# Three edits in a three-layer model kernel: no w rows in the delta rule, expert weights stored by 16 KB rows, router gates computed behind the first one-hot

## The chip, the cores and the metric

The kernel runs on one core of a Trainium2 chip. A core has TensorE (PE; its weight loads are listed as PEld), VectorE (DVE), ScalarE (ACT), GpSimd (POOL) and SyncE (SP, which here issues nearly all DMAs). The metric is the device time of one execution in microseconds, the median of several runs.

## The reference

x is 256 tokens of 1024 values, all float32. First block: RMS norm; a token mixer that adds a gated linear attention (4 heads) and a gated delta rule (8 heads of 128, both directions, chunks of 64 in the reference), and a projection; then a router (4 groups of 8 experts, the best group, its best two experts) and 32 experts of hidden width 256. Second block: two layers, each a mixer (retention with window attention; a Fourier mixer), layer norm, a router of the same form and 32 experts of hidden width 512, layer norm.

Per head and chunk of the delta rule, with decay g and rates beta:

```
unit_lower = strict_lower((k*beta) @ k.T * decay) + I
u = solve(unit_lower, v*beta);  w = solve(unit_lower, k*beta*exp(g))
v_new = u - w @ state
o = (q*exp(g)) @ state + attn @ v_new
state = exp(g_last)*state + (k*exp(g_last-g)).T @ v_new
```

An expert computes `(silu(x @ w_gate) * (x @ w_up)) @ w_down`; a token's output is the sum of its two experts weighted by the gates.

## The kernel before, in words

One program, stage after stage; each stage has a program for each engine, and a barrier ends it.

**Delta rule** (`stage_gdn`, L1027). The 256 tokens are two tiles j of 128, which serve as chunks of 128; d is the direction. Two heads (a = 0, 1) go through one iteration, four iterations in all. An iteration multiplies the inverse `XT` (the inverse of unit_lower, turned) with the scaled values and keys: u (L1315) and w (L1317, both copied out by ACT, L1140 and L1141). The state is k-tail times u of the first chunk (L1325, copied by DVE at L1208). Then w times state (L1335), q times state (L1338), DVE's subtraction (L1215) and scaling (L1219), and the output sums (L1328, L1347, DVE at L1227). Between them stand the steps of the next pair's inverse: turned k and v (L1250), inner products and update of 32-blocks (L1261 to L1275, DVE at L1187, L1195, L1196), outer product and update (L1285, L1294, ACT at L1117, L1123). The scaled copies of k and v are made by ACT for head 0 (12 operations, L1111) and by DVE for head 1 (3 operations, L1180). GpSimd first clears XT (L1092) and spreads the inverted blocks (L1100). The order on each engine is written out by hand.

**Output and router** (`stage_out_route`, L1545), three times: once in the first block ("one") and once in each later layer ("l"). After the logits DVE runs a strict sequence of small operations (`Order`: each waits for the one before): best group, the others masked, best expert, masked, second best (L1710 to L1745); TensorE counts each token's place in its expert's list (L1629) and then runs products whose result nobody reads (`keep_busy`, L180); DVE computes the gates (L1748 to L1756), places and counts (L1760 to L1762).

**Experts** (`stage_packed`, L1852). An expert takes up to 64 tokens (`CAP`); experts go in 16 pairs, which share the array, 64 columns each. One-hot matrices (L2072, DVE) gather the tokens by a product (L1937, L1938); gate, up (L1956) and down (L1982) follow; the result is multiplied by the gate, split in two parts and scattered by products (L1966, L1967). Weights come in chunks of 2 MB (16 KB a partition) through a ring of 8 places ("one") or 11; SP issues chunk i when the chunk that held its place is used (L1831). A pair has 3 chunks in "one" and 6 in the wide layers. There a chunk is one expert's matrix (`whole`, L1806) for 14 of the 16 pairs: rows of 16 KB, and a product waits for both experts' chunks (L1948, L1950). For the first and last pair, and in "one", a chunk holds both experts' part, as two rows of 8 KB a partition. DVE does `overflow` (L2090) behind the first one-hot; if an expert had over 64 tokens, `stage_general` adds the rest.

## Time and profile before

| | us |
|---|---|
| median of 3 runs | 1875.26 (1873.71 to 1881.07) |
| the profiled execution | 1875.66 |
| its span, first to last instruction | 1873.8 |
| TensorE busy | 1764.7 (94%) |
| VectorE busy | 693.8 (37%) |
| ScalarE busy | 394.9 (21%) |

A time of the profile is counted from the first instruction. A busy TensorE is not TensorE at its peak: its instructions overlap, and their ends are modelled. The stages named below lie at 349.8 to 414.2 (delta rule), 414.2 to 481.3 (mixing, output and router "one"), 481.3 to 725.8 (narrow experts), 904.6 to 1341.5 and 1420.0 to 1856.3 (wide experts).

### The profile page before, as it was taken

The page shows a single profiled execution, that of the slowest core. Times are in us where ns is not written, and L with a number is a line of the kernel's source. Part 1 is how long each engine was busy: PE and PEld are TensorE (multiplying, and loading weights), DVE is VectorE, ACT ScalarE, POOL GpSimd, SP SyncE. Part 2 cuts the span into 40 slices and gives each one's busy share as a digit, 9 for nine tenths or more (in the row PEclk, how much of TensorE's full clock was granted, in tenths as well). Part 3 has the DMA queues.
Part 4 walks back from the last instruction along what each step waited for, and adds up shares of the span by engine and source line. Part 5 has one row for each costly group of instructions (what it writes and reads, how often), then busy time and mean ns, then how long its engine had stood idle before and what let it go on. Part 6 is the DMA issues. An engine that isn't in the chain of part 4 may idle for free. (4 is left out here: it accounts for less than half of the span.)

```text
span 1873.8 us, 21089 instructions
## 1 busy us (share of the span) xinstructions
PE 1764.7 (94%) x8722; PEld 919.3 (49%) x8722; DVE 693.8 (37%) x1440; ACT 394.9 (21%) x689; POOL 62.9 (3%) x66
## 2 busy tenths in 40 slices
PE   7999999998999997999999999999799999999995
PEld 6885445674555554565444344434364443444342
DVE  3558774562433434444322222212433222222124
ACT  2421332341222122231211111111122111111111
POOL 0000000600000000210000000000000000000000
PEclk9999999999999998999999999999999999999998
DMA  5343332018599991926799999999698999999995
GB/s 208 136 157 147 135 135 50 1 52 348 238 412 420 412 409 42 347 92 268 331 428 429 428 428 429 430 430 426 270 425 340 428 429 428 430 429 429 429 426 219
DMA packets 74532, 583.26 MB, mean 311 GB/s; under 512 B 19323, under 2 KB 21499, under 8 KB 31421
## 3 DMA queue, kind: packets, MB, share of 16 engines
q1 hardware_dynamic: 69677, 580.20, 74.9%
q10 hardware_dynamic: 4752, 1.61, 0.4%
q8 instruction: 75, 1.23, 0.3%
q14 instruction: 28, 0.23, 0.0%
HBM read 578.61 MB, written 3.15 MB: 310 GB/s over the span
## 5 line engine op out<-in xcount | busy, mean ns | idle before, releaser
L1956 PE MATMUL gate_ps_l<-pool,hT 128*64 128x512 f32 x576 | 156.5, 605 | 10.9 <-DMA pool<-in_expert_w_gate 5.6
L1956 PE MATMUL up_ps_l<-pool,hT 128*64 128x512 f32 x576 | 141.7, 595 | 8.8 <-DMA pool<-in_expert_w_up 7.5
L1982 PE MATMUL y_ps_l<-pool,hidden_l 128*64 128x512 f32 x576 | 145.4, 595 | 4.2 <-DMA pool<-in_expert_w_down 2.7
L389 PE MATMUL proj_ps<-pool,hT 128*128 128x512 f32 x320 | 138.3, 592 | 0.0
L2122 DVE SCALAR_TENSOR_TENSOR y_low_l<-y_ps_l,slot_gate_l,y_high_l 128x512 fp32r<-128x512 f32 x64 | 47.9, 751 | 193.6 <-ACT y_high_l L2063 193.6
L381 PE MATMUL proj_ps<-hT,pool 128*128 128x256 f32 x512 | 111.9, 380 | 0.0
L381 PEld LDWEIGHTS proj_ps<-hT,pool 128*128 128x128 f32 x512 | 96.9, 190 | 14.8 <-issue 1.8
L2112 DVE TENSOR_TENSOR hidden_l<-hidden_l,up_ps_l 128x512 f32<-128x512 f32 x32 | 22.0, 687 | 209.2 <-PE up_ps_l L1956 209.2
L1956 PEld LDWEIGHTS gate_ps_l<-pool,hT 128*64 128x64 f32 x576 | 50.7, 140 | 98.5 <-issue 98.5
L389 PEld LDWEIGHTS proj_ps<-pool,hT 128*128 128x128 f32 x320 | 60.8, 190 | 74.4 <-issue 74.1
L1956 PE MATMUL gate_ps_l<-gate_room,hT 128*64 128x512 f32 x224 | 86.0, 624 | 2.6 <-DMA gate_room<-in_expert_w_gate 2.6
L2063 ACT ACTIVATE y_high_l<-y_ps_l,slot_gate_l 128x512 fp32r<-128x512 f32 x64 | 44.0, 687 | 205.5 <-PE y_ps_l L1982 205.0
L1956 PEld LDWEIGHTS up_ps_l<-pool,hT 128*64 128x64 f32 x576 | 45.5, 137 | 85.0 <-issue 85.0
L1982 PEld LDWEIGHTS y_ps_l<-pool,hidden_l 128*64 128x64 f32 x576 | 46.5, 137 | 79.0 <-issue 69.6
L2048 ACT ACTIVATE hidden_l<-gate_ps_l 128x512 f32<-128x512 f32 x32 | 34.8, 1088 | 219.2 <-PE turn_ps_l L2000 219.2
L2087 DVE SCALAR_TENSOR_TENSOR x<-x,gather_ps_l 128x512 f32<-128x512 f32 x64 | 42.5, 684 | 97.3 <-PE gather_ps_l L1967 97.3
L2040 ACT ACTIVATE hT<-gather_ps_l 128x512 f32<-128x512 f32 x64 | 38.3, 598 | 163.8 <-PE gather_ps_l L1938 163.8
L1937 PE MATMUL gather_ps_l<-onehot_l,h_high_l 128*128 128x256 f32 (+1 forms) x288 | 70.5, 285 | 1.6 <-DVE onehot_l L2072 1.6
L1956 PE MATMUL up_ps_l<-store,hT 128*64 128x512 f32 x224 | 70.8, 595 | 0.0
L1938 PE MATMUL gather_ps_l<-onehot_l,h_low_l 128*128 128x256 f32 (+1 forms) x288 | 69.2, 281 | 0.0
L1956 PE MATMUL up_ps_l<-gate_room,hT 128*64 128x512 f32 x160 | 63.7, 595 | 1.3 <-DMA gate_room<-in_expert_w_up 1.3
L1982 PE MATMUL y_ps_l<-gate_room,hidden_l 128*64 128x512 f32 x160 | 60.3, 595 | 0.2 <-ACT hidden_l L2053 0.2
(549 smaller groups left out, 2837.8 us busy)
## 6 DMA issues: line engine op xcount, KB each, us to landing
pool<-in_expert_w_up SPq DMA_DIRECT2D x36, 2048.0 KB, 30.9
pool<-in_expert_w_down SPq DMA_DIRECT2D x36, 2048.0 KB, 29.6
pool<-in_expert_w_gate SPq DMA_DIRECT2D x36, 2048.0 KB, 31.0
pool<-in_w_in_blocks SPq DMA_DIRECT2D x18, 2048.0 KB, 8.0
gate_room<-in_expert_w_gate SPq DMA_DIRECT2D x14, 2048.0 KB, 26.6
store<-in_expert_w_up SPq DMA_DIRECT2D x14, 2048.0 KB, 22.3
pool<-in_moe_w_gate SPq DMA_DIRECT2D x12, 2048.0 KB, 12.5
pool<-in_moe_w_up SPq DMA_DIRECT2D x12, 2048.0 KB, 12.0
```

What stands on the lines that cost most here:

```text
L381: last = mm(pp[:, n % 2, m * T:(m + 1) * T], wbuf[n % 2][:, c, m * P:(m + 1) * P], k.hT[:, c, :], start=(c == 0), stop=(c == KC - 1))
L389: last = mm(pp[:, n % 2, j * W:(j + 1) * W], k.hT[:, c, j * P:(j + 1) * P], wbuf[n % 2][:, c, :], start=(c == 0), stop=(c == KC - 1))
L1937: mm(at, k.h_high[:, j, c], moving, start=(j == 0), stop=False)
L1938: last = mm(at, k.h_low[:, j, c], moving, start=False, stop=(j == NJ - 1))
L1956: last = mm(out[e * CAP:(e + 1) * CAP, 0:H], xg(part * r + c)[:, 0, at:at + CAP], ex.weights(i, e, c), start=(part + c == 0), stop=(part = ...
L1982: last = mm(Y[e * CAP:(e + 1) * CAP, n], hidT[:, part * r + c, e * CAP:(e + 1) * CAP], ex.weights(i, e, c)[:, n * W:(n + 1) * W], start=(p ...
L2040: nc.scalar.activation(xg(n * per[b], per[b])[:, :, 0:width], got, ACT.Copy).then_inc(s_xg, 1)
L2048: nc.scalar.activation(hid[:].rearrange("p (c n) -> p n c", c=HT), G[:, 0:H].rearrange("p (n c) -> p n c", c=HT), ACT.Silu).then_inc(s_sg, 1)
L2063: nc.scalar.activation(yh[:, n], Y[:, n], ACT.Copy, scale=slot_gate[:, 0:1]).then_inc(s_yh, 1)
L2087: nc.vector.scalar_tensor_tensor(out=xs, in0=xs, scalar=1.0 if p else alpha, in1=scatter_bank[o], op0=ALU.mult, op1=ALU.add).then_inc(s_ad ...
L2112: nc.vector.tensor_tensor(hidden, hidden, Up[:, 0:H].rearrange("p (n c) -> p c n", c=HT), ALU.mult).then_inc(s_hid, 1)
L2122: nc.vector.scalar_tensor_tensor(out=yl[:, n], in0=Y[:, n], scalar=slot_gate[:, 0:1], in1=yh[:, n].bitcast(F32), op0=ALU.mult, op1=ALU.sub ...
```

## The change

Delta rule: w is not formed. The state is multiplied by k itself (not scaled, not through the inverse), DVE forms `rest` = v*beta - beta*exp(g)*(k @ state) in `rest_of`, and the inverse is applied to it: v_new = inverse @ rest, copied out by ACT. u is formed for the first chunk alone. ACT makes the scaled copies of both heads, 6 operations each. XT has two sets, cleared by GpSimd at the start. The outer steps of the next pair are issued head by head between the links of the chain. The attention's squares get places of their own.

Experts: the host stores every chunk as 128 rows of 16 KB that hold both experts' part (`chunks`); `whole` is gone, and every product waits for its own chunk alone. `stage_general` reads the same layout.

Router: masking takes one fused operation for two or three; counts are a product of their own ahead of the places; slots count from 1, which saves the subtraction; the gates move into `gates_and_overflow` behind the first one-hot, with the wait for ACT's exponentials; after the places TensorE runs one product of 256 columns instead of two of 512.

```diff
-    out["slot"] = np.tile(np.arange(CAP, dtype=np.float32), (P, 1))
+    out["slot"] = np.tile(np.arange(1, CAP + 1, dtype=np.float32), (P, 1))
     return np.ascontiguousarray(np.concatenate([out[k] for k in TABLE], 1))
...
-                    nc.gpsimd.memset(XT[a][:], 0.0).then_inc(s_zero[a], 1)
+                    for n in range(2):
+                        nc.gpsimd.memset(XTF[n][a][:], 0.0).then_inc(s_id[a], 1)
...
                 def scaled(it):
-                    act.wait_ge(s_turned[0], it + 1)
-                    h = it * HP
-                    for dst, half, f in ((kbg2, 0, k.beg), (ktl2, 0, k.et), (vb2, 1, k.beta)):
+                    for a, h in heads(it):
+                        act.wait_ge(s_turned[a], it + 1)
                         for d, j in units():
-                            nc.scalar.activation(dst[it % 2][0][:, d, j], TB[0][:, half, j], ACT.Copy,
-                                                 scale=f[:, d, j, h:h + 1]).then_inc(s_nb[0], 1)
-
+                            nc.scalar.activation(vb2[it % 2][a][:, d, j], TB[a][:, 1, j], ACT.Copy,
+                                                 scale=k.beta[:, d, j, h:h + 1]).then_inc(s_nb[a], 1)
                         for d in range(2):
-                            nc.scalar.activation(XT[a][HALF[d], d, :, HALF[1 - d]], by_tile(L[a][HALF[d], 1]),
-                                                 ACT.Copy).then_inc(s_x1[a], 1)
+                            nc.scalar.activation(ktl2[it % 2][a][:, d], TB[a][:, 0, d], ACT.Copy,
+                                                 scale=k.et[:, d, d, h:h + 1]).then_inc(s_nb[a], 1)
...
+                def new_out(it):
+                    for a in A:
+                        act.wait_ge(s_vn[a], it + 1)
+                        nc.scalar.activation(vn[a][:], M2[a][:, 1], ACT.Copy).then_inc(s_vns[a], 1)
...
-                        nc.scalar.activation(us[a][:], M1[a][:], ACT.Copy).then_inc(s_uws[a], 1)
-                        nc.scalar.activation(wT[a][:], M2[a][:], ACT.Copy).then_inc(s_uws[a], 1)
-                    if it + 1 < NI:
+                        act.wait_ge(s_u[a], it + 1)
+                        nc.scalar.activation(us[a][:], M1[a][:, 0], ACT.Copy).then_inc(s_us[a], 1)
...
+                        outer_out(it + 1, 0)
+                    new_out(it)
+                    if more:
+                        outer_inverse(it + 1, 0)
+                        outer_out(it + 1, 1)
+                        outer_inverse(it + 1, 1)
...
-                def scaled(it, n):
-                    h = it * HP + 1
-                    dst, half, f = ((kbg2, 0, k.beg), (ktl2, 0, k.et), (vb2, 1, k.beta))[n]
-                    dve.wait_ge(s_turned[1], it + 1)
-                    tt(dst[it % 2][1][:], bc(TB[1][:, half], 1, 2), bc(f[:, :, :, h], 3, P),
-                       ALU.mult).then_inc(s_nb[1], 1)
...
+                def rest_of(it, a):
+                    h = it * HP + a
+                    dve.wait_ge(s_ks[a], it + 1)
+                    for d in range(2):
+                        nc.vector.scalar_tensor_tensor(
+                            out=rest[a][:, d], in0=M2[a][:, 1, d], scalar=k.nbeg[:, d, 1 - d, h:h + 1],
+                            in1=vb2[it % 2][a][:, d, 1 - d], op0=ALU.mult, op1=ALU.add).then_inc(s_rest[a], 1)
+                    for d in range(2):
+                        j = 1 - d
+                        tt(qs[a][:, j], M2[a][:, 0, d], k.eg[:, d, j, h:h + 1].broadcast_to([P, P]),
+                           ALU.mult).then_inc(s_rest[a], 1)
...
                         nc.vector.tensor_copy(S[a][:], M2[a][:, 0]).then_inc(s_s[a], 1)
                     if more:
-                        scaled(it + 1, 0)
-                        inner_inverse(it + 1)
+                        inner_inverse(it + 1, 0)
                     for a in A:
-                        dve.wait_ge(s_ws[a], it + 1)
-                        for d in range(2):
-                            tt(vn[a][:, d], us[a][:, d, 1 - d], M2[a][:, 1, d], ALU.subtract).then_inc(s_vn[a], 1)
+                        rest_of(it, a)
+                    if more:
+                        inner_inverse(it + 1, 1)
                     for a, h in heads(it):
-                        for d in range(2):
-                            j = 1 - d
-                            tt(qs[a][:, j], M2[a][:, 0, d], k.eg[:, d, j, h:h + 1].broadcast_to([P, P]),
-                               ALU.mult).then_inc(s_eg[a], 1)
-                    if more:
-                        scaled(it + 1, 1)
-                        scaled(it + 1, 2)
-                    for a, h in heads(it):
-                        dve.wait_ge(s_eg[a], 2 * it + 2)
+                        dve.wait_ge(s_rest[a], 4 * it + 4)
                         dve.wait_ge(s_o[a], it + 1)
-                        tt(k.ob[:, :, h * GDN_D:(h + 1) * GDN_D], qs[a][:], M1[a][:, 0], ALU.add).then_inc(s_hd[a], 1)
-                    if more:
-                        for a in A:
-                            dve.wait_ge(s_hd[a], it + 1)
...
-                        for d, j in units():
-                            mm(M1[a][:, d, j], XT[a][:, d, j], vb[a][:, d, j], start=True, stop=True)
-                        for d, j in units():
-                            last = mm(M2[a][:, d, j], kbg[a][:, d, j], XT[a][:, d, j], start=True, stop=True)
-                        last.then_inc(s_uw[a], 1)
+                        for d in range(2):
+                            last = mm(M1[a][:, 0, d], XT[a][:, d, d], vb[a][:, d, d], start=True, stop=True)
+                        last.then_inc(s_u[a], 1)
                     if more:
                         turned(it + 1)
                         inner(it + 1)
+                    for a in A:
+                        pe.wait_ge(s_us[a], it + 1)
+                        for d in range(2):
+                            last = mm(M2[a][:, 0, d], ktl[a][:, d], us[a][:, d], start=True, stop=True)
+                        last.then_inc(s_kv[a], 1)
                     for a, h in heads(it):
-                        pe.wait_ge(s_uws[a], 2 * it + 2)
                         for d in range(2):
-                            last = mm(M2[a][:, 0, d], ktl[a][:, d, d], us[a][:, d, d], start=True, stop=True)
-                        last.then_inc(s_kv[a], 1)
-                        for d in range(2):
-                            mm(M1[a][:, 0, d], k.aT[:, h, d, d], us[a][:, d, d], start=(d == 0), stop=False,
+                            mm(M1[a][:, 1, d], k.aT[:, h, d, d], us[a][:, d], start=(d == 0), stop=False,
                                skip_group_check=True)
                     if more:
                         inner_update(it + 1)
                     for a, h in heads(it):
                         pe.wait_ge(s_s[a], it + 1)
+                        for to, g in ((1, GDN_H + h), (0, h)):
+                            for d in range(2):
+                                j = 1 - d
+                                last = mm(M2[a][:, to, d], k.conv[:, g, j * P:(j + 1) * P], S[a][:, d],
+                                          start=True, stop=True)
+                        last.then_inc(s_ks[a], 1)
+                    if more:
+                        outer(it + 1, 0)
+                    for a in A:
+                        pe.wait_ge(s_rest[a], 4 * it + 4)
                         for d in range(2):
-                            mm(M2[a][:, 1, d], wT[a][:, d, 1 - d], S[a][:, d], start=True, stop=True)
+                            last = mm(M2[a][:, 1, d], XT[a][:, d, 1 - d], rest[a][:, d], start=True, stop=True)
+                        last.then_inc(s_vn[a], 1)
+                    if more:
+                        outer_update(it + 1, 0)
+                        outer(it + 1, 1)
+                    for a, h in heads(it):
+                        pe.wait_ge(s_vns[a], it + 1)
                         for d in range(2):
-                            j = 1 - d
-                            last = mm(M2[a][:, 0, d], k.conv[:, h, j * P:(j + 1) * P], S[a][:, d],
-                                      start=True, stop=True)
-                        last.then_inc(s_ws[a], 1)
-                    if more:
-                        outer(it + 1)
-                        outer_update(it + 1)
-                    for a, h in heads(it):
-                        pe.wait_ge(s_vn[a], 2 * it + 2)
-                        for d in range(2):
-                            last = mm(M1[a][:, 0, 1 - d], k.aT[:, h, d, 1 - d], vn[a][:, d], start=False, stop=True,
+                            last = mm(M1[a][:, 1, 1 - d], k.aT[:, h, d, 1 - d], vn[a][:, d], start=False, stop=True,
                                       skip_group_check=True)
                         last.then_inc(s_o[a], 1)
+                    if more:
+                        outer_update(it + 1, 1)
...
-                for j in range(NJ + 1):
-                    for i in range(min(j + 1, NJ)):
+                for i in range(NJ):
+                    last = nc.tensor.matmul(counts, ones, sel[:, i], start=(i == 0), stop=(i == NJ - 1))
+                last.then_inc(s_count, 1)
+                for j in range(NJ):
+                    for i in range(j + 1):
                         t = before if i == j else ones
-                        last = nc.tensor.matmul(pp[:, j], t, sel[:, i], start=(i == 0), stop=(i == min(j, NJ - 1)))
+                        last = nc.tensor.matmul(pp[:, j], t, sel[:, i], start=(i == 0), stop=(i == j))
                 last.then_inc(s_pos, 1)
-                keep_busy(k, tp[:, 0], 2)
+                ident = k.table("ident")
+                nc.tensor.matmul(tp[:, 0, 0:2 * P], ident, bc(ident, 1, 2), start=True, stop=True)
...
-                o(ts(gs, gs, -1.0, BIG, ALU.add, ALU.mult))
-                for j in range(NJ):
-                    f = fine[:, j].rearrange("p (g e) -> p g e", g=NG)
-                    o(tt(f, f, bc(gs[:, j], 2, EPG), ALU.add))
+                by_group = fine.rearrange("p j (g e) -> p j g e", g=NG)
+                o(stt(out=by_group, in0=bc(eq[:], 3, EPG), scalar=-BIG, in1=by_group, op0=ALU.mult, op1=ALU.add))
                 first_max(fine, NE, rank[:, NG:], m[:, 1], s1[:])
-                o(ts(s2, s1[:], -BIG, None, ALU.mult))
-                o(tt(fine, fine, s2, ALU.add))
+                o(stt(out=fine, in0=s1[:], scalar=-BIG, in1=fine, op0=ALU.mult, op1=ALU.add))
                 first_max(fine, NE, rank[:, NG:], m[:, 2], s2)
                 tt(sel[:], s1[:], s2, ALU.add).then_inc(s_sel, 1)
                 tt(m[:, 3], m[:, 2], m[:, 1], ALU.subtract).then_inc(s_d, 1)
...
                 dve.wait_ge(s_sel, 1)
+                dve.wait_ge(s_count, 1)
+                o(nc.vector.tensor_reduce(k.count[:], counts, AX.X, ALU.max))
                 dve.wait_ge(s_pos, 1)
-                pl = k.place[:, :, 0:NE]
-                o(stt(out=pl, in0=pp[:, 0:NJ], scalar=1.0, in1=sel[:], op0=ALU.add, op1=ALU.mult))
-                o(ts(pl, pl, -1.0, None, ALU.add))
-                o(nc.vector.tensor_reduce(k.count[:], pp[:, NJ], AX.X, ALU.max))
+                o(stt(out=k.place[:, :, 0:NE], in0=pp[:], scalar=1.0, in1=sel[:], op0=ALU.add, op1=ALU.mult))
...
-    def whole(self, p):
-
-        return self.parts == 2 and 0 < p < NE // 2 - 1
...
-            if self.whole(pair):
-                sp.dma_start(self.places[i % room].rearrange("p (c n) -> p c n", c=2 * r),
-                             self.views[what][:, 2 * pair + part]).then_inc(self.s_landed[i % room], 16)
-            else:
-                sp.dma_start(self.places[i % room].rearrange("p (e c n) -> p e c n", e=2, c=r),
-                             self.views[what][:, 2 * pair:2 * pair + 2, part * r:(part + 1) * r]).then_inc(
-                                 self.s_landed[i % room], 16)
+            sp.dma_start(self.places[i % room], self.dram[what][pair, part]).then_inc(self.s_landed[i % room], 16)
...
-                    steps = ex.steps(p)
+                    steps = ex.parts
                     r = KC // steps
                     b, q = ex.batch_of[p]
                     for part in range(steps):
                         i = p * CP + what * ex.parts + part
                         pe.wait_ge(*ex.landed(i))
-                        if ex.whole(p):
-                            pe.wait_ge(*ex.landed(i + 1))
...
-                def overflow():
+                def gates_and_overflow():
                     order = Order(dve, k.order["dve"])
...
+                    s1, s2, (m, ge) = k.over, k.gates[:, :, 0:NE], k.chosen
+                    tt = nc.vector.tensor_tensor
+                    dve.wait_ge(k.s_gate_exps, 2)
+                    order(nc.vector.tensor_reduce(m[:, 4], ge[:], AX.X, ALU.add))
+                    order(nc.vector.tensor_scalar(m[:, 5], m[:, 3], 1.0, None, ALU.add))
+                    order(tt(m[:, 5], m[:, 5], m[:, 4], ALU.mult))
+                    order(nc.vector.reciprocal(m[:, 5], m[:, 5]))
+                    order(tt(m[:, 6], m[:, 5], m[:, 3], ALU.mult))
+                    order(tt(s1[:], s1[:], bc(m[:, 5], 2, NE), ALU.mult))
+                    order(tt(s2, s2, bc(m[:, 6], 2, NE), ALU.mult))
+                    order(tt(s2, s1[:], s2, ALU.add))
...
+    def chunks(w):
+
+        per = CHUNK // (2 * w.shape[-1])
+        rows = w.shape[-2] // P
+        w = w.reshape(w.shape[:-3] + (NE // 2, 2, P, rows // per, per, w.shape[-1]))
+        n = w.ndim - 6
+        w = w.transpose(tuple(range(n)) + tuple(n + i for i in (0, 3, 2, 1, 4, 5)))
+        return np.ascontiguousarray(w.reshape(w.shape[:n + 3] + (CHUNK,)))
```

## Rows read from the trace of the kernel before

**Rows 1.** The page, part 2: GB/s moved in 40 slices of the span.

```profile
GB/s 208 136 157 147 135 135 50 1 52 348 238 412 420 412 409 42 347 92 268 331 428 429 428 428 429 430 430 426 270 425 340 428 429 428 430 429 429 429 426 219
```

**Rows 2.** Three stages: length, busy us by engine, clock, DMA share, GB/s.

```profile
349.83:414.20 64.37, 58.79 (x776) 52.12 (x776) 37.80 (x114) 32.12 (x106) 12.00 (x18) 1.00 0.01 2
...
481.33:725.80 244.47, 242.01 (x1592) 137.65 (x1592) 91.46 (x163) 57.66 (x96) 0.00 (x0) 1.00 0.87 355
...
904.61:1341.50 436.89, 419.58 (x2048) 176.75 (x2048) 98.85 (x172) 68.49 (x97) 0.00 (x0) 0.99 0.96 409
```

**Rows 3.** PE timeline, second wide layer: start, us, instruction, [idle before].

```profile
1799.20 1.12 PE L1956 MATMUL gate_ps_l<-gate_room,hT 128*64 128x512 f32 x2 [2.58 <-DMA gate_room<-in_expert_w_gate]
```

**Rows 4.** Busy time in stretches of the expert layers and before first releases.

```profile
500.00:600.00 100.00, 99.94 (x674) 56.39 (x671) 39.60 (x69) 21.04 (x35) 0.00 (x0) 1.00 1.00 414
950.00:1130.00 180.00, 179.13 (x875) 72.96 (x874) 44.66 (x77) 28.32 (x40) 0.00 (x0) 1.00 1.01 429
...
1421.60:1427.90 6.30, 6.30 (x42) 3.83 (x43) 0.09 (x1) 1.19 (x2) 0.00 (x0) 1.00 0.00 0
```

**Rows 5.** Timeline, delta rule: two iterations' starts, the last iteration, its end.

```profile
389.42 1.13 PE L1315 MATMUL gdn_u_ps<-pool 128*128 128x128 f32 x8 [0.79 <-DVE pool L1227]
...
404.01 1.13 PE L1315 MATMUL gdn_u_ps<-pool 128*128 128x128 f32 x8 [0.80 <-DVE pool L1227]
...
404.98 1.06 PE L1317 MATMUL gdn_w_ps<-pool 128*128 128x128 f32 x8
...
405.87 1.06 PE L1315 MATMUL gdn_u_ps<-pool 128*128 128x128 f32 x8
...
413.18 0.74 DVE L1227 TENSOR_TENSOR pool<-pool,gdn_u_ps 128x256 f32<-128x256 f32 x2
```

**Rows 6.** Groups of one iteration (389.40 to 403.99): busy us, mean ns.

```profile
L1196 DVE TENSOR_TENSOR pool<-pool,gdn_level_ps 64x256 f32<-64x256 f32 x4 | 1.7, 413 | 0.0
...
L1215 DVE TENSOR_TENSOR pool<-pool,gdn_w_ps 128x128 f32<-128x128 f32 x4 | 0.9, 282 | 0.0
...
L1180 DVE TENSOR_TENSOR pool<-gdn_turn_ps,beta_exp_g 128x512 f32<-128x512 f32 x1 | 0.7, 680 | 0.0
```

**Rows 7.** Timeline at the start of the delta rule.

```profile
349.82 0.99 POOL L1092 MEMSET pool<- 128x512 f32 x2 [1.28 <-POOLq L792]
...
352.57 0.55 PEld L1261 LDWEIGHTS gdn_level_ps<-pool,store 64*64 64x64 f32 x16 [0.76 <-POOL pool L1100]
```

**Rows 8.** Timeline of the router of the second wide layer.

```profile
1410.93 5.40 PE L180 MATMUL turned_ps_l<-tables 128*128 128x512 f32 x12
...
1412.78 0.42 DVE L1740 TENSOR_TENSOR logits_l<-logits_l,eq_l 128x32 f32<-128x32 f32 x2
...
1416.57 1.30 PE L1629 MATMUL place_ps_l<-sel_l,router_tables_l 128*128 128x32 f32 x10 [0.24 <-DVE sel_l L1745]
...
1417.70 1.96 PE L180 MATMUL turned_ps_l<-tables 128*128 128x512 f32 x4
...
1419.96 0.42 DVE L2072 TENSOR_TENSOR onehot_l<-tables,place 128x256 fp32r<-128x256 f32 x1 [0.79 <-PEq L1583]
```

**Rows 9.** Last pair of the second wide layer, PE's timeline.

```profile
1836.31 7.09 PE L1956 MATMUL up_ps_l<-pool,hT 128*64 128x512 f32 x32
...
1849.13 3.60 PE L1982 MATMUL y_ps_l<-gate_room,hidden_l 128*64 128x512 f32 x16
```

**Rows 10.** Busy time in and after a wait of 1.7 and of 2.5 us.

```profile
1165.40:1167.10 1.70, 0.08 (x2) 0.12 (x4) 0.95 (x2) 0.69 (x1) 0.00 (x0) 1.00 0.97 414
1167.10:1171.00 3.90, 3.90 (x20) 1.58 (x22) 0.13 (x1) 0.00 (x0) 0.00 (x0) 1.00 1.01 433
...
1799.10:1803.00 3.90, 3.80 (x10) 1.29 (x12) 0.00 (x0) 0.00 (x0) 0.00 (x0) 0.56 1.01 433
```

**Rows 11.** Its last two chunks: issue ns, issue times, us to landing.

```profile
L1836 SPq DMA_DIRECT2D gate_room<-in_expert_w_down x1: 7336/7336/7336, 1813.7 to 1813.7; - x1
...
DMA to landing us min/median/max: 34.5/36.4/38.2
```

More of the change, by code:

```diff
@@ L307, in stage_project @@
     small = [P, 2, NJ, GDN_H]
-    k.g, k.gcum, k.eg, k.et, k.beta, k.nbeta, k.beg = (k.sb(n, small) for n in (
-        "g", "g_cum", "exp_g_cum", "exp_g_tail", "beta", "minus_beta", "beta_exp_g"))
+    k.g, k.gcum, k.eg, k.et, k.beta, k.nbeta, k.nbeg = (k.sb(n, small) for n in (
+        "g", "g_cum", "exp_g_cum", "exp_g_tail", "beta", "minus_beta", "minus_beta_exp_g"))
     k.base = k.sb("block_inverse", [P, 2, 2 * NJ, GDN_H, BS])
@@ L1958, in hidden @@
                                           stop=(part == steps - 1 and c == r - 1))
-                                if ex.whole(p) and c == r - 1 and e == 0:
-                                    last.then_inc(ex.s_used, 1)
                         last.then_inc(ex.s_used, 1)
@@ L1984, in down @@
                                           start=(part + c == 0), stop=ends)
-                                if ex.whole(p) and ends and n == 1 and e == 0:
-                                    last.then_inc(ex.s_used, 1)
                             if ends and n == 0:
@@ L2098, in _ @@
                 onehot(0)
-                overflow()
+                gates_and_overflow()
                 dve.wait_ge(s_pm, 1)
@@ L2915, in lay_out @@
         "router_b": np.ascontiguousarray(np.concatenate([a["router_coarse_b_2"], a["router_fine_b_2"]], 1)),
-        "expert_w_gate": a["expert_w_gate_2"], "expert_w_up": a["expert_w_up_2"],
-        "expert_w_down": a["expert_w_down_2"],
+        **{f"expert_w_{n}": chunks(a[f"expert_w_{n}_2"]) for n in ("gate", "up", "down")},
         "ln1_gain": a["ln1_gain_2"], "ln1_bias": a["ln1_bias_2"],
```

205 lines of the change are left out of this document (94 added, 111 removed).

## The prediction

> **What bounds the kernel now.** I read the bandwidth line of the page first, then the busy time by stage, then the timeline around each stage's first and last wait. The page's chain of waits is no help here: its pieces begin at 1858.67, so it explains the last 15 us alone. The bandwidth line shows two kinds of stretch: near 430 GB/s in the two wide expert layers (from slice 20 on), and low values before and between [rows 1]. By stage [rows 2]: the delta rule takes 64.37 us with 2 GB/s, so only its engines count; the narrow expert layer has TensorE busy 242.01 of 244.47 us, so TensorE sets its end and faster weights cannot; a wide layer has TensorE busy 419.58 of 436.89 us at 409 GB/s. In the wide layers TensorE does wait for chunks in the second half, 2.58 us at the worst place shown [rows 3]. Between the filling of the ring and the first release the transfers stand still: 0 GB/s for 6.3 us before the second wide layer's first release [rows 4]. From there they run back to back (429 GB/s), so the layer's last chunk lands a fixed time after its first product. Hence a microsecond saved anywhere before that product is a microsecond off the end, and one saved in the middle of a wide layer is worth nothing.
>
> **Delta rule.** An iteration is one period of 14.59 us (389.42 to 404.01; four starts that far apart), and from the last start to the last sum it is 413.92 - 404.01 = 9.91 us [rows 5].
> Products: a head has 18 full-size ones before (4 for u, 4 for w, 2 for the state, 2 and 2 for the output, 2 with w, 2 with q) and 14 after (2 for u, 2 state, 2 and 2 output, 2 with k, 2 with q, 2 for the new values). For two heads that is 36 - 28 = 8 fewer. Each is 2 instructions, and 8 instructions start within 0.89 us (404.98 to 405.87 [rows 5]), so 8 x 0.22 = 1.78 us.
> Waits removed: TensorE stood 0.80 us before u for the sums at L1227 [rows 5]; these were queued behind VectorE's two scalings of 0.68 each [rows 6], which go to ScalarE. ScalarE takes 6 scalings of the second head, drops 6 of the first head's 12, and drops w's two copies for two of half the width: it has no more to do than before, and lies off the path until its last copies.
> Waits added: v_new needs the new `rest`, and behind it on VectorE stands the second head's inner inverse. Between the first head's k and q products and the second head's outer product VectorE has 8 operations of 0.23 (0.9 / 4 at L1215, the nearest row) and one inner inverse (two additions of 1.7 / 4 = 0.43 as at L1196 and two of half the width, 1.3 by estimate) [rows 6], 3.1 us; TensorE has 8 products and two groups of small ones there, 2.5 us by estimate. So it waits 0.6. At the end u of the second head waits for two copies of ScalarE behind the last outer update, 0.4 by estimate (one operation of VectorE of that size takes 0.28 [rows 6]). Sum: 14.59 - 1.78 - 0.80 + 1.0 = 13.0, a gain of 1.6 in each of 3 periods, 4.8. Ends: 0 if the longer serial chain (state, k product, rest, new values, copy, output) sets the period as it is; 3.0 if VectorE hides all of it.
> Start: GpSimd clears four blocks instead of two (0.99 for two) ahead of the spread blocks, and TensorE already waits there for GpSimd (0.76) [rows 7]: +1.0, at the least 0.
> Tail: u and w were 32 instructions, now 8 (-2.68); the extra link (two products 0.44, drain and a copy on ScalarE 0.7, an estimate from 0.28 for half the width) costs +1.1: -1.5, between 0 and -2.5.
> Delta rule: -4.8 + 1.0 - 1.5 = **-5.3** (0 to -9.5). No transfer is needed in it; the loads of the next stage start as it ends and move with it.
>
> **Router, three times.** In the selection five small operations become two fused ones; the two at L1740 alone took 0.42 [rows 8], so the five some 1.1 and the two 0.5: 0.6 by estimate. But TensorE's fill of 12 instructions holds it until 1410.93 + 12 x 0.43 = 1416.1, and the places started at 1416.57 [rows 8]: only 0.45 of it counts.
> From the places to the one-hot it is 1419.96 - 1416.57 = 3.39 now. The releaser is TensorE's sequencer at the stage's end: the fill of four (1417.70 + 1.96 = 1419.66) ends 0.30 before the one-hot starts [rows 8]. After: two instructions of half the width, 1.13 + 2 x 0.21 + 0.25 + 0.30 = 2.1. VectorE's gates (eight operations between the selection and the places) are gone from there, and its last one, the place, ends 1.30 + 0.05 + 0.23 = 1.6 after the start, so TensorE stays the later. Gain 3.39 - 2.1 + 0.45 = 1.73 each, 3 x 1.73 = **-5.2** (-4.4 to -6.2; VectorE as the last with the 0.79 it shows now gives 1.4 each).
> The gates stand behind the first one-hot instead, with the wait for ScalarE's exponentials; queued behind them are the overflow flags and the first gated one-hot, some 2 us later than now relative to it. TensorE reads that only after the gathers and the first gate product (two parts of 3.6 us [rows 9]): hidden. Without that cover it would cost 2 each. No transfer moves with them, and no other queue is passed.
>
> **Expert weights.** Bytes, chunks, ring and issues on SP stay (96 per wide layer, 48 in the narrow one). In the narrow layer 16 KB rows may raise the rate from 414 to 429 GB/s [rows 4]; TensorE sets its end, so 0. In the wide layers 14 of 16 pairs had 16 KB rows already; what changes there is that each product waits for one chunk. That moves waits inside a stretch that the transfers set: 0, except at the end. There TensorE came out of its last wait at 1799.20 (2.58 late, then slow [rows 3, 10]) and ran without a wait to the end, so that its last part started at 1849.13, 0.9 after the chunk had landed at 1813.7 + 34.5 = 1848.2 [rows 9, 11]. After, it starts as the chunk lands, if the step before is done: the second up chunk lands two chunks ahead, some 9.7 earlier, at 1838.5; product 3.5, then the 2.2 between up's end (1836.31 + 7.09 = 1843.40) and down's start (3.5 before 1849.13), first part of down 3.5: 1847.7, just in time. So -0.9. The last pair's six chunks take 2.097 MB / 429 = 4.89 instead of up to 2.097 / 414 = 5.07 each: -0.4 of at most 1.1. Together -1.3 a layer, **-2.6** (0 to -4).
> The down products now take both column halves row by row, so the first half is ready 1.8 us later; the copies behind it are read after the next gate product (7 us): hidden.
> The Trainium skill, page "DMA: Bandwidth & Descriptors", section "Why small descriptors are slow (HBM only)", speaks against the 0.4: joining descriptors pays only up to 256 B, so 8 KB and 16 KB rows should move alike. The trace does not agree fully (414 and 429 GB/s). By the page the sum would be 0.8 less.
>
> Nothing for the rest: one-hot slots counted from 1, minus beta in place of beta, own places for the attention's squares are the same instructions on other data, and the general path of the experts has no instruction in the profile.
>
> **Sum.** -5.3 - 5.2 - 2.6 = -13.1. The profiled execution took 1875.66 us (span 1873.8 and 1.9 around it), 0.4 over the median of 1875.26. So 1862.6, or 1862.2 against the median: I say 1862.
>
> **Rivals.**
> (a) The delta rule gives nothing: the longer chain within an iteration sets the period. For it: six links from engine to engine in a row instead of five; against it: the only long wait in the row of u is the 0.80 for VectorE [rows 5], and VectorE loses more than the chain adds to it. Route and experts 7.8, start and tail 0.5: 1875.3 - 8.3 = 1867 (1866 to 1868).
> (b) More: VectorE hides all waits (3.0 a period), and each route gains 2.1: 9.5 + 6.2 + 4 = 19.7, 1856.
> (c) Slower: TensorE's clock. The fill behind the places is cut, and in the wide layers each part now waits by itself, about 4.9 - 3.5 = 1.4 us six times a pair instead of up to 2.6 three times. After the 2.5 us wait the granted clock was 0.56, near 1.2 GHz, for 3.9 us; after a wait of 1.7 us it stayed 1.00 [rows 10]. If the many short waits pulled it down and it stayed there, a part would take 7.0 instead of 3.5 and, over 4.9, cost 2.1 each; from 7 parts on (13.1 / 2.1 = 6.2) the kernel is slower than now. Through the last pair of both layers, 12 parts: 1862 + 25 = 1887. The rows speak against it: shorter waits were harmless.
> The Trainium skill, page "TensorE: Matmul & The Clock Gate", section "HAM oscillation — how this bites in real kernels", tells of a loop with a DMA wait in every tile that falls to the low clock each time. That is (c); the trace bears it out for the 2.5 us wait and not for the 1.7 us one.
> (d) The chunks bring nothing and the clock stays: 1865. I count it in the forecast's own range.
>
> **Chances.** Forecast (1858 to 1866) 0.62, (a) 0.22, (b) 0.12, (c) 0.04. Half a per cent is 9.4 us, about what a measurement of this kernel can tell from no change. Faster by more, under 1865.9: the forecast, (b) and a tenth of (a), 0.76; within: the rest of (a), 0.20; slower 0.04. The range 1856 to 1868 holds the forecast, most of (a) and half of (b).
>
> **What would show it.** Starts of u (4 instructions a head) 13.0 apart, not 14.6; the wait of 0.80 before u gone; waits of TensorE for L1172-like operations of VectorE (`rest`) near 0.5. First one-hot 2.1 after the places' start, not 3.39, in all three routes. In the wide layers no clock under 0.9, waits under 1.5 us, and the last part of down starting within 0.2 of its chunk. The narrow layer's 244.5 us unchanged. Wrong would be: periods still above 14, a low clock in the wide layers' second half, or a narrow layer that got shorter.

## The result, and the profile after

The changed kernel takes 1873.59 us (median of 20 runs, 1865.15 to 1876.84), the kernel before in the same rounds 1877.55. The ratio is 0.9978, 95% interval 0.9968 to 0.9987: 4 us faster, where 13 were forecast. The profiled execution took 1873.66 (span 1871.8).

First the busy time by stage, to read against [rows 2, 4]: delta rule, the narrow layer's middle, the second wide layer ([rows 2] has the first one, 436.89 us), and 6.8 us behind the second router (columns: stretch, length, busy us of PE, PEld, DVE, ACT, POOL with the number of instructions, granted clock, DMA share, GB/s).

```profile
350.71:410.33 59.62, 55.30 (x712) 46.35 (x713) 31.59 (x102) 30.06 (x107) 12.96 (x20) 1.00 0.01 2
...
500.00:600.00 100.00, 99.96 (x667) 57.87 (x662) 38.59 (x68) 22.34 (x39) 0.00 (x0) 1.00 0.99 417
...
1417.48:1854.10 436.62, 418.97 (x2048) 171.06 (x2048) 99.75 (x180) 68.47 (x97) 0.00 (x0) 1.00 0.96 409
899.80:906.60 6.80, 6.80 (x28) 5.11 (x29) 1.33 (x6) 1.19 (x2) 0.00 (x0) 0.51 0.00 0
```

The delta rule lost 4.8 us, a wide layer is about as long as it was, and the last row is new: TensorE busy all the time at half clock (0.51, about 1.2 GHz). The delta rule's timeline answers to [rows 5]:

```profile
388.07 1.47 PE L1317 MATMUL gdn_u_ps<-pool 128*128 128x128 f32 x8
...
401.14 1.47 PE L1317 MATMUL gdn_u_ps<-pool 128*128 128x128 f32 x8
...
409.20 0.81 DVE L1231 TENSOR_TENSOR pool<-pool,gdn_u_ps 128x256 f32<-128x256 f32 x2 [1.67 <-PE gdn_u_ps L1354]
```

The period is 401.14 - 388.07 = 13.07, and no wait stands before u any more. Then the second router, to read against [rows 8], and the gathers and first gate product behind it:

```profile
895.91 0.53 PE L1638 MATMUL logit_ps_l<-sel_l,router_tables_l 128*128 128x32 f32 x4
896.27 0.83 PE L1643 MATMUL place_ps_l<-sel_l,router_tables_l 128*128 128x32 f32 x6
896.94 0.68 PE L1646 MATMUL turned_ps_l<-tables 128*128 128x256 f32 x2
...
897.92 0.42 DVE L2045 TENSOR_TENSOR onehot_l<-tables,place 128x256 fp32r<-128x256 f32 x1 [0.48 <-PEq L1594]
898.40 0.33 PE L1918 MATMUL gather_ps_l<-onehot_l,h_high_l 128*128 128x128 f32 x1 [0.78 <-DVE onehot_l L2045]
...
899.57 0.28 PE L1918 MATMUL gather_ps_l<-onehot_l,h_high_l 128*128 128x128 f32 x1
899.68 0.38 PE L1919 MATMUL gather_ps_l<-onehot_l,h_low_l 128*128 128x128 f32 x1
...
904.26 4.76 PE L1935 MATMUL gate_ps_l<-first_room,hT 128*64 128x512 f32 x16
```

The one-hot starts 2.0 after the first count product (2.1 was forecast). But 1.3 us into the gathers an instruction takes 0.38, then 0.42, for 0.28: the clock has fallen, the gathers start every 0.21 us for every 0.11, and the first gate part takes 4.76 for 3.65. The first release (the end of the first product that frees the place of a chunk, so that the next transfer can start) comes 11.14 us after the one-hot; before it was 912.5 - 904.61 = 7.89.

The ledger: each number is a difference of two start times (or an end) in the timeline of its kernel. "Alone" is the kernel before with that part only, "before 2" and "after 2" are second profiles. Fill is TensorE's products that nobody reads. With the router's edit the count products stand 0.36 us ahead of the places; a row that ends at the places includes them.

| stretch, us | before | before 2 | delta alone | router alone | chunks alone | after | after 2 |
|---|---|---|---|---|---|---|---|
| delta rule, first turn to mixer's fill | 64.38 | 64.39 | 59.58 | 64.37 | 64.38 | 59.58 | 59.59 |
| from there to the first places | 63.70 | 62.63 | 64.76 | 64.06 | 63.52 | 64.73 | 64.84 |
| router 2, places to one-hot | 3.40 | 3.40 | 3.39 | 1.65 | 3.39 | 1.65 | 1.64 |
| one-hot to first release | 7.89 | 7.89 | 7.90 | 11.14 | 7.90 | 11.14 | 11.14 |
| first release to last product | 424.95 | 425.00 | 425.11 | 426.20 | 423.71 | 425.00 | 425.18 |
| out product to places of router 3 | 43.30 | 44.57 | 44.57 | 43.25 | 46.25 | 44.93 | 46.63 |
| router 3, one-hot to first release | 7.90 | 11.20 | 11.19 | 11.16 | 7.89 | 7.89 | 7.90 |
| first release to last product | 424.87 | 424.89 | 424.79 | 426.47 | 423.85 | 425.14 | 425.14 |

Wherever the stretch behind a one-hot is 3.3 longer, the clock is low for 6.8 us in it.

### The profile page after: what moved, and what is told of

It reads as the page before. It is cut to its first block and busy times, and to the rows that moved or that the text cites. A ratio compares the mean times of both kernels' runs of the same rounds, so it can differ in the third digit from the quotient of the medians.

```text
span 1871.8 us, 20896 instructions
## 1 busy us (share of the span) xinstructions
PE 1761.8 (94%) x8652; PEld 905.1 (48%) x8652; DVE 685.3 (37%) x1416; ACT 392.6 (21%) x689; POOL 63.6 (3%) x68
## 5 line engine op out<-in xcount | busy, mean ns | idle before, releaser
L1935 PE MATMUL up_ps_l<-pool,hT 128*64 128x512 f32 x576 | 129.2, 596 | 9.9 <-DMA pool<-in_expert_w_up 9.9
L1935 PE MATMUL gate_ps_l<-pool,hT 128*64 128x512 f32 x576 | 128.5, 594 | 5.5 <-DMA pool<-in_expert_w_gate 5.2
L1957 PE MATMUL y_ps_l<-pool,hidden_l 128*64 128x512 f32 x576 | 129.2, 596 | 3.6 <-ACT hidden_l L2026 2.4
L1935 PEld LDWEIGHTS gate_ps_l<-pool,hT 128*64 128x64 f32 x576 | 40.6, 137 | 90.5 <-issue 77.1
L1935 PEld LDWEIGHTS up_ps_l<-pool,hT 128*64 128x64 f32 x576 | 39.2, 137 | 90.2 <-issue 72.5
L1957 PEld LDWEIGHTS y_ps_l<-pool,hidden_l 128*64 128x64 f32 x576 | 39.3, 137 | 83.9 <-issue 70.9
L1918 PEld LDWEIGHTS gather_ps_l<-onehot_l,h_high_l 128*128 128x128 f32 x288 | 56.3, 195 | 4.6 <-DVE onehot_l L2045 2.4
L1603 PE MATMUL out_ps_l<-store,hT 128*128 128x512 f32 x128 | 55.7, 593 | 2.4 <-PEq L2698 1.3
L1919 PEld LDWEIGHTS gather_ps_l<-onehot_l,h_low_l 128*128 128x128 f32 x288 | 56.5, 196 | 0.6
L1935 PE MATMUL gate_ps_l<-gate_room,hT 128*64 128x512 f32 x224 | 50.5, 594 | 5.2 <-DMA gate_room<-in_expert_w_gate 5.1
```

Of the source, the lines that this page charges most:

```text
L1603: last = nc.tensor.matmul(y[:, j, n, :], k.hT[:, c, j * P:(j + 1) * P], w_out[:, c, n * W:(n + 1) * W], start=(c == 0), stop=(c == KC - 1))
L1918: mm(at, k.h_high[:, j, c], moving, start=(j == 0), stop=False)
L1919: last = mm(at, k.h_low[:, j, c], moving, start=False, stop=(j == NJ - 1))
L1935: last = mm(out[e * CAP:(e + 1) * CAP, 0:H], xg(part * r + c)[:, 0, at:at + CAP], ex.weights(i, e, c), start=(part + c == 0), stop=(part = ...
L1957: last = mm(Y[e * CAP:(e + 1) * CAP, n], hidT[:, part * r + c, e * CAP:(e + 1) * CAP], ex.weights(i, e, c)[:, n * W:(n + 1) * W], start=(p ...
```

## The experiments

**One part at a time.** Each kernel is the one before with the edits of one part, and the last is the changed kernel unaltered.

```diff
+ delta_alone:  only the edits of the mixer and the delta rule
+ router_alone: only masking, counts, slots from 1, gates behind the one-hot, shorter fill
+ chunks_alone: only chunks(), load(), weights(), and the waits for one chunk
```

> The kernel before with the delta rule's part of the change alone. Theory 1 (every step saves what the traces show, and stretches of low TensorE clock in places where TensorE sets the time take it back): starts of u 13.07 apart, the stage 4.7 shorter; the time 4.7 lower, ratio 0.9975, give or take one or two stretches of low clock (1.7 us of TensorE's work each). Theory 2 (the new chunks make the wide layers longer and eat the gain): the same 4.7, and no low clock that the kernel before does not have.

> The kernel before with the router's part alone. Theory 1: first one-hot 1.8 earlier in each of the three routers, 5.3 in all, but where the clock falls to half in the gathers behind a router (3.4 us of lost work there in the changed kernel) that router is no gain: between 0 and 5.3 lower, ratio 0.9972 to 1.000, and the trace shows the low clock at about 905 or 1420 when it is near 1.000. Theory 2: 5.3 lower in full, 0.9972.

> The kernel before with the expert weights' new layout and waits alone. Theory 1: from the first release to the end of a wide layer 428.6 as in both kernels, the four stretches of low clock behind waits of 2.6 us gone, which cost nothing; time within 1 us, ratio 0.9995 to 1.0005. Theory 2: 4 to 8 us longer, ratio 1.002 to 1.004, the chunks landing further apart than 4.89.

> The changed kernel once more, unaltered. Theory 1: the same stages to 0.1 us wherever the clock is full, and the difference to the first profile is the stretches of low clock alone, which need not lie where they lay; ratio 0.998. If the change itself causes them, they stand at 898 and 1408 again; if they come and go from one execution to the next, some of them are gone and the time is lower by 1.7 to 3.4 for each. Theory 2: the ledger of the stages as before, no stage moved by over 0.3.

Measured: 0.9986 (0.9976 to 0.9996), 1.0009 (0.9998 to 1.0019), 1.0000 (0.9987 to 1.0013) and 0.9977 (0.9965 to 0.9989). Alone, the router's part saves nothing: it has 1.75 less from the places to the one-hot three times, and two stretches of low clock cost 3.3 us each. The two stretches in its profile:

```profile
900.40:907.20 6.80, 6.80 (x29) 5.28 (x30) 1.37 (x7) 1.19 (x2) 0.00 (x0) 0.51 0.00 0
1418.30:1425.10 6.80, 6.80 (x32) 5.17 (x33) 1.72 (x8) 1.19 (x2) 0.00 (x0) 0.56 0.02 10
```

The chunks alone shorten each wide layer by 1.2 and 1.0, and theory 2 falls with that. Their time does not resolve these 2.3 us (1.0000, give or take 0.13%). What theory 1 had not expected: with the router's edit alone the wide layers are 1.2 and 1.6 longer, and in the whole change the chunks' gain is gone.

**The fill.** Is the cut fill what lets the clock fall? One kernel puts the old fill back; two add fill at the head of the expert stage, where TensorE waits for the one-hot (the second of them drops the fill ahead of it); the fourth is the kernel before again.

```diff
  fill_back, behind the places:
-                nc.tensor.matmul(tp[:, 0, 0:2 * P], ident, bc(ident, 1, 2), start=True, stop=True)
+                keep_busy(k, tp[:, 0], 2)
  fill_behind_256, ahead of the first gather:
+                nc.tensor.matmul(TP[:, 0:2 * P], ident, bc(ident, 1, 2), start=True, stop=True)
                 gather(0, 0, groups[0])
  fill_behind_512: no fill behind the places, and there
+                keep_busy(k, TP[:], 1)
```

> The changed kernel with the old fill behind the places (four instructions of 512 columns for two of 256), nothing else. Theory 1 (the cut fill is what lets TensorE's clock fall in the gathers of the second router): the one-hots 1.2 later in each router, 3.6 in all, but the gathers of the second router at full clock, from the one-hot to the first gate product 4.20 for 6.34 and the first part 3.7 for 4.8, 3.3 back; the time within 2 us of the changed kernel, ratio to the kernel before 0.9965 to 0.9985. Theory 2 (low clock falls where it does by the run's timing, whatever the fill): the second router still has it, and the time is 3.6 higher, ratio 0.9995 to 1.000.

> The changed kernel with two more instructions of 256 columns that nobody reads, at the head of the expert stage on TensorE, where it waits for the one-hot anyway. Theory 1: the one-hot where it is now, the first gather 0 to 0.2 later, and if so little fill is enough, the gathers of the second router at full clock and in the third router more often than not: 3.3 to 6.6 lower than the changed kernel, ratio to the kernel before 0.9942 to 0.996. If it is not enough: as the changed kernel, 0.998. Theory 2: 0.998, with the low clock at the second router as before.

> The changed kernel without any fill between the places and the end of the stage, and two instructions of 512 columns at the head of the expert stage instead. Theory 1: the end of the stage 0.3 earlier, so the one-hot up to 0.3 earlier; the fill of 0.86 then holds the first gather to about where it is now or 0.3 later; the gathers at full clock: 3 to 6 lower than the changed kernel, ratio to the kernel before 0.9945 to 0.9965. Theory 2: 0.998, with the low clock at the second router.

> The kernel before once more, unaltered, for a second profile. Theory 1: no low clock in the gathers of the second router (one-hot to first gate product 4.20 again). In the third router the first profile had none, but the delta rule alone and the chunks alone, with the old fill, had one: so it may have one here, and then the first profile stood some 3 us low for its kernel. Theory 2: the low clock behind the second router shows here too.

Measured: 0.9976 (0.9966 to 0.9987), 0.995 (0.9932 to 0.9968), 0.9959 (0.9946 to 0.9972); the last, one execution, 1881.63. With 256 columns behind, TensorE idles 0.30 where it idled 0.78, and both stretches from one-hot to first gate product run at full clock:

```profile
897.71 0.67 PE L1965 MATMUL turn_ps_l<-tables 128*128 128x256 f32 x2 [0.30 <-PEq L1594]
898.19 0.33 PE L1918 MATMUL gather_ps_l<-onehot_l,h_high_l 128*128 128x128 f32 x1
```

```profile
897.71:906.60 8.89, 8.89 (x56) 5.55 (x58) 2.97 (x14) 1.20 (x2) 0.00 (x0) 1.00 0.02 9
1413.94:1422.80 8.86, 8.86 (x56) 5.55 (x58) 2.98 (x14) 1.20 (x2) 0.00 (x0) 1.00 0.01 2
```

But with the old fill put back the clock fell all the same, 2.7 us into the gathers, and the kernel before fell behind its third router, which its first profile does not show:

```profile
899.80:906.60 6.80, 6.80 (x21) 3.06 (x22) 0.18 (x1) 0.60 (x1) 0.00 (x0) 0.50 0.00 0
```

```profile
1425.80:1432.60 6.80, 6.80 (x23) 3.48 (x24) 0.00 (x0) 0.65 (x2) 0.00 (x0) 0.50 0.00 0
```

So neither theory held whole, and four more runs followed: the fill behind the one-hot with the router's part alone and with the kernel before, and second profiles of the two kernels in question.

```diff
  router_fill_behind, before_fill_behind, each on its own kernel:
+                nc.tensor.matmul(TP[:, 0:2 * P], ident, bc(ident, 1, 2), start=True, stop=True)
                 gather(0, 0, groups[0])
```

> The router's part alone, with two more instructions of 256 columns behind the one-hot. Theory 1 (the cut fill makes the fall of the clock likely, the router's own saving is real): the gathers of the second and third router at full clock, 3.3 to 6.6 lower than the router alone, ratio to the kernel before 0.996 to 0.9985. Theory 2 (low clock falls where it likes): as the router alone, 1.000 to 1.001.

> The kernel before with the same two instructions behind the one-hot and nothing else. Theory 1: of its four profiles in which router and fill are as before, none has low clock in the gathers of the second router and two have it in the third (3.3 us); if the fill prevents that, 1.6 lower on average, ratio 0.9985 to 1.000. Theory 2: with low clock as likely in any gather as in any other, the fill changes nothing: 1.000, and the low clock turns up in the gathers.

> The changed kernel with the old fill behind the places, a second profile. Theory 1: the second router's gathers at full clock here (one-hot to first gate product 4.20), as in the four profiles of the old fill with the old router; the first profile's fall was one of the rarer ones. Theory 2: the fall stands there again, or in the third router.

> The changed kernel with 256 columns of fill behind the one-hot, a second profile. Theory 1: the gathers of both later routers at full clock again (one-hot to first gate product 4.20 and from there to the first release 3.7). Theory 2: a fall in one of the two.

Measured: 0.9976 (0.9965 to 0.9987) for the router's part, which alone had 1.0009; 0.9987 (0.9976 to 0.9998) for the kernel before. The old fill put back fell in the same place again:

```profile
902.40:909.20 6.80, 6.80 (x23) 3.24 (x24) 0.05 (x1) 0.60 (x1) 0.00 (x0) 0.53 0.00 0
```

The count over all profiles so far, of low clock in the gathers behind the second router: old router 0 of 5 (one of them with fill behind the one-hot); new router with the cut fill 3 of 3, with the old fill 2 of 2; with fill behind the one-hot 0 of 4. Behind the third: old router 2 of 4, new router 1 of 5, fill behind 0 of 5 (the kernel before with it among them). So the low clock takes back what the router saves: the fill behind the one-hot returned 0.33% to the router alone, about two falls of 3.3 us. How much of the router's saving reaches the time is less sure. With that fill in both kernels the medians are 1873.90 with the router's part and 1875.11 without, their intervals overlap, and the part's wide layers are 1.3 and 0.9 us longer in the trace. The cut fill as such is not the cause of the fall: with the old fill it came too. It goes with the new router's sequence behind the second router, but the same sequence stands in the third router, where it fell in 1 of 5; what decides stays open.

**Where the chunks' gain went.** From the landing times, 66 chunks of a wide layer take 323.5 to 324.0 us in every kernel without the router's edit and 324.4 to 325.0 in every one with it. By destination, median in the middle of the layers: chunks into the pool and the store land 4.89 to 4.90 us apart in both; those into `gate_room` and `first_room` 4.85 and 4.84 before, 4.89 after. These two are allocated behind two small tiles of the router that were local to its stage before; they begin 96 bytes further on for it. Theory 3, formed on that: the place of a chunk in on-chip memory sets its rate; theory 4: something else in the router's edit does.

```diff
  after_placed_back: the rooms where they were
-        k.chosen = k.sb("chosen_max", [P, 8, NJ]), k.sb("group_exps", [P, NJ, NG])
         k.first_room = k.sb("first_room", [P, CHUNK])
+        k.chosen = k.sb("chosen_max", [P, 8, NJ]), k.sb("group_exps", [P, NJ, NG])
  fill_behind_placed: fill_behind_256, chosen and count ahead of pool; gates, place, over behind first_room
```

> The changed kernel with its two new small tiles allocated behind the rooms, so that the rooms begin at 150272 and 183040 as in the kernel before; the same instructions. Theory 3: chunks into the rooms 4.842 apart again, those into pool and store 4.895; each wide layer from the first release to its end 1.1 shorter, some 424; ratio to the kernel before 0.9965 for 0.9978. Theory 4: rooms at 4.895, 425.1, ratio 0.998.

> The changed kernel with the fill behind the one-hot, and the small tiles allocated elsewhere so that pool, store and the two rooms each begin at a multiple of 256 bytes; the same instructions. Theory 3 (the place of a chunk in on-chip memory sets its rate): all chunks of the wide layers land 4.84 apart for 4.895, 85 of them 4.5 sooner in each layer, as TensorE waits some 13 us in all there; 9 lower than with the fill alone, ratio to the kernel before 0.990 (0.988 to 0.992). Theory 4 (something else of the router's edit slows the transfers, and place has no part): 4.895 as it is, ratio 0.995.

Measured: 0.9967 (0.9955 to 0.9978) and 0.9936 (0.9922 to 0.995). With the rooms back, chunks into them land 4.84 apart again, and the wide layers are 1.2 and 1.0 shorter than in the changed kernel, the size expected. First the changed kernel, from first release to last product, then that one:

```profile
909.06:1334.06 425.00, 409.48 (x1992) 164.59 (x1988) 93.97 (x161) 66.58 (x94) 0.00 (x0) 1.00 0.99 420
1425.37:1850.51 425.14, 409.54 (x1992) 164.64 (x1988) 94.05 (x161) 66.59 (x94) 0.00 (x0) 1.00 0.99 420
```

```profile
906.18:1330.01 423.83, 409.03 (x1992) 164.82 (x1988) 94.03 (x161) 66.61 (x94) 0.00 (x0) 1.00 0.99 421
1421.54:1845.70 424.16, 409.37 (x1992) 164.63 (x1988) 94.13 (x161) 66.58 (x94) 0.00 (x0) 1.00 0.99 421
```

With all four regions on multiples of 256 bytes:

```profile
904.93:1327.23 422.30, 408.92 (x1992) 164.88 (x1988) 94.02 (x161) 66.60 (x94) 0.00 (x0) 1.00 0.99 423
1417.61:1839.79 422.18, 409.06 (x1992) 164.88 (x1988) 94.11 (x161) 66.58 (x94) 0.00 (x0) 1.00 0.99 423
```

Each layer is 2.7 to 3.0 shorter (4.5 was expected: the chunks land 4.85 to 4.86 apart by the median, not 4.84). The ratio of 0.9936 lies between the two theories' 0.990 and 0.995, so the time alone does not decide; the landing times and the layers' lengths do, for theory 3 in its direction. Why the last 0.01 to 0.02 a chunk is missing stays open, and so does what other places than these would do. This kernel takes 1863.74 us (median of 6 runs), 12.9 below the 1876.67 of the kernel before in its rounds, and beats both.

## Why the prediction was wrong

Three steps of the prediction failed: that a microsecond saved ahead of a wide layer's first product is one off the end (the gathers between took 3.25 us more), that the stage behind the delta rule moves with it (it got 1.0 longer), and that nothing but the row's length acts on the transfers' rate in the wide layers (-2.6 was forecast for both layers, +0.3 came).

- **Delta rule, -5.3 forecast, -4.8 measured.** Period 13.07 (13.0 said); start +0.9 (u 362.05 - 350.75 = 11.30 after the first turn for 10.38; +1.0 said); tail 410.33 - 401.14 = 9.19 for 10.23, so -1.0 where -1.5 was said. Rival (a) is out. But "move with it" failed: the next stage is 0.4 to 2.5 us longer in the eight profiles with this edit so far (64.5 to 64.8 from the mixer's fill to the first places) than in the six without (62.4 to 64.1). The load of the output norm's gain is issued 16.5 us after the mixer's fill in all of them, behind five weight chunks, but lands 39.6 to 39.9 after it with the edit and 38.7 to 39.4 without. VectorE waits for it, and TensorE for VectorE (4.30 us in the changed kernel for 3.62). First the kernel before, then the changed one:

```profile
453.47 1.28 DVE L1702 SCALAR_TENSOR_TENSOR gate_room<-x,rstd_one,gain_one 128x1024 f32<-128x1024 f32 x1 [6.08 <-DMA gain_one<-in_norm_w]
454.81 1.97 PE L1600 MATMUL turned_ps_one<-tables,gate_room 128*128 128x128 f32 x8 [3.62 <-DVE gate_room L1702]
```

```profile
450.24 1.28 DVE L1717 SCALAR_TENSOR_TENSOR gate_room<-x,rstd_one,gain_one 128x1024 f32<-128x1024 f32 x1 [6.76 <-DMA gain_one<-in_norm_w]
451.58 1.21 PE L1611 MATMUL turned_ps_one<-tables,gate_room 128*128 128x128 f32 x8 [4.30 <-DVE gate_room L1717]
```

  That is 0.7 of the 1.0 us between these two profiles. The products behind the wait, partly at low clock in both, take the rest (9.56 for 9.18). Why the load lands later stays open.
- **Router, -5.2 forecast.** The one-hot's own steps held: the first count product follows the fill ahead of it 0.4 sooner in the first two routers (0.45 said), and the one-hot comes 2.0 after it (2.1 said) in all three. The step that failed is the one behind them. The prediction took a microsecond saved there as one off the end, with the 7.89 us from the one-hot to the first release as they were; behind the second router they became 11.14, in both profiles of the changed kernel, and that 3.25 of low clock eats nearly two of the three gains of 1.75. Rival (c) named the clock, but expected the fall from the waits in the wide layers, where the changed kernel shows none (waits of TensorE for a chunk there are now about 1.2), and gave it 0.04. It also named the cut fill, and the fall came with the old fill too.
- **Base.** The sum was made against an execution that had no low clock behind its third router; the second profile of the same kernel had 3.3 there and 1.3 in the stretch ahead. One profile of a kernel whose clock falls here and there is one draw. The median of the kernel before was 1877.55 in the 20 runs beside the changed kernel's, 2.3 above the 1875.26 of the sum.
- **Expert weights, -2.6 forecast.** Alone the edit gave -1.2 and -1.0, near the -1.3 a layer of the sum. The late last part was read rightly, if a little large (-0.9): from the last landing to the last product 3.70 for 4.33 and 4.48, the part starting with its chunk:

```profile
1846.85 3.65 PE L1957 MATMUL y_ps_l<-gate_room,hidden_l 128*64 128x512 f32 x16 [0.22 <-DMA gate_room<-in_expert_w_down]
```

  In the whole change nothing of it is left (+0.1 and +0.3 a layer): the router's two small tiles moved two chunk rooms, a cost that the prediction had no term for.
- **16 KB rows.** The prediction read 414 against 429 GB/s [rows 4] as an effect of the row's length and put 0.4 us a layer on it. Those two rows cannot show that: in the narrow layer TensorE sets the pace (busy 99.94 of 100.00 us), and with 16 KB rows it moved 417. But the term itself held, if not by those rows. The last pair's chunks went from 8 KB to 16 KB rows with the same destinations: into the pool they land some 4.97 us apart in the kernel before and 4.89 with the chunks alone, and the six take 29.7 us for 29.3. The Trainium skill's page "DMA: Bandwidth & Descriptors", section "Why small descriptors are slow (HBM only)", says that joining descriptors is only worth it up to 256 B. Here going from 8 KB to 16 KB was worth 1.6%, so the trace does not agree, and the measurement decides.

In the profiles, change against before: ahead of the delta rule +0.9 (it begins anywhere from 347.4 to 351.5 in the profiles, whatever the kernel), delta rule -4.8, mixing +1.0, first router -1.7, on to the second -0.3, second router -1.75 and behind it +3.25, wide layer +0.05, between the layers +1.0, third router -0.1 (its 1.7 eaten by 1.6 of low clock in its fill), wide layer +0.3, end +0.2: -2.0, the difference of the spans. Of the 11.1 us that this falls short of the forecast, the delta rule's 0.5, the mixing's 1.0, the 3.25 and the wide layers' 2.9 make 7.7. The rest lies in stretches that differ about as much between the two profiles of the kernel before, and was not traced to the change. The medians, over many draws, say -4.0.

## What to carry to other kernels

Price what comes behind a step that is made shorter: a row of small products and a wait ahead of a TensorE-bound stretch cost 3.3 us of clock here, and two instructions of fill in the wait won them back. Give a new small tile a place where it moves no transfer's target, and compare landing intervals by destination, not only the mean rate; and read the effect of a row's length where the transfers set the pace and the destination stays the same. Take several profiles of the kernel before when low clock shows up at different places from one execution to the next.

## What the runs showed of the hardware that was not expected

- A fall of the clock in the gathers behind a router lasted 6.8 us each time, at a granted clock of 0.50 to 0.56 in the stretches shown, with TensorE busy throughout and only 0.78 us of idle ahead of the gathers. With fill behind the one-hot none came in the gathers of the second and third router in six profiles. Without it, behind the second router, it came in six of six profiles with the new router (the kernel with the rooms back is the sixth) and in none of four with the old one.
- Transfers of 2 MB in 16 KB rows landed 4.83 to 4.86 us apart by the median into on-chip regions that begin at a multiple of 256 bytes, and 4.89 to 4.90 into regions 96 or 128 bytes off such a multiple. The instructions are the same; shown by moving the regions. Other offsets were not tried.
- Into the same region, 2 MB landed some 4.97 us apart in 8 KB rows and 4.89 in 16 KB rows (the last pair of a wide layer).
